# Three equal column chunks for the latent projection of a decoder layer

## The edit

`LAT_COLS` lists the first column and the width of each latent chunk. The sizes of the weight loads and splits, the layout of the weights in HBM, the width of the matmuls and of the copies all follow from it. There are still three chunks, 12 copies and 288 matmuls.

```diff
-LAT_COLS = [(0, 256), (256, 256), (512, 160)]
+LAT_COLS = [(0, 224), (224, 224), (448, 224)]
```

## The computation

```python
IN_SPLITS = (POOL_WIDTH, Q_LORA_RANK, KV_LORA_RANK, QK_ROPE_DIM, D_MODEL, D_MODEL)  # 512, 384, 256, 32, 1024, 1024
...
h = modulate(rms_norm(x, norm_mix[l]), mod[:, 1, 0], mod[:, 1, 1])
u_pool, q_lat, kv_lat, k_rope, g_pool, g_mla = jnp.split(h @ w_in[l], split_pts, axis=-1)
...
q = (rms_norm(q_lat, q_a_norm[l]) @ w_q_up[l]).reshape(B, S, N_HEADS, QK_HEAD_DIM)
kv = (rms_norm(kv_lat, kv_a_norm[l]) @ w_kv_up[l]).reshape(B, S, N_HEADS, QK_NOPE_DIM + V_HEAD_DIM)
```

## Baseline

| | |
|---|---|
| time, median of 3 runs | 1109.05 us (1107.43 to 1109.75) |
| the profiled execution's own time | 1108.44 us |
| its span | 1106.3 us |
| TensorE busy | 1061.5 us, 96% of the span |
| VectorE, ScalarE, GpSimd busy | 523.7, 368.3, 71.6 us |
| share of TensorE in the chain that ended last | 90% |
| latent projection, copies of its tiles | 412.33 to 435.62 us (starts) |

### Profiler output for the unedited kernel

How to read it: one execution, slowest core, us unless ns; L and a number is a source line. 1 busy time by engine, 2 the same in 40 slices (tenths; PEclk the granted TensorE clock), 3 DMA queues, 4 the chain that set the end, 5 groups by cost and what they waited for, 6 DMA issues and landing times.

```text
span 1106.3 us, 12576 instructions
## 1 busy us (share of the span) xinstructions
PE 1061.5 (96%) x4860; PEld 874.5 (79%) x4860; DVE 523.7 (47%) x669; ACT 368.3 (33%) x498; POOL 71.6 (6%) x58
## 2 busy tenths in 40 slices
PE   3999999999999979979999999979999999999998
PEld 2888888888888869768788887858888888888886
DVE  5765564655553262758565455363323333322221
ACT  6532223232121232564444443232322323221110
POOL 0000000000000000850100004200000000000000
PEclk9999999999999989999999999989999999999999
DMA  9764545454763212222121222313232222222222
GB/s 353 293 249 157 224 164 217 176 192 157 245 238 104 102 51 97 91 73 79 39 76 38 76 75 78 114 38 114 76 114 81 109 91 98 90 79 87 95 86 94
DMA packets 28874, 138.56 MB, mean 125 GB/s; under 512 B 3248, under 2 KB 3504, under 8 KB 20912
## 3 DMA queue, kind: packets, MB, share of 16 engines
q1 hardware_dynamic: 28848, 138.23, 34.9%
HBM read 136.12 MB, written 2.10 MB: 125 GB/s over the span
## 4 chain that ended last, share of the span: by engine, by line
PE 90%; POOL 3%; DVE 3%; ACT 2%; DMA 1%; issue 1%; SPq 1%; ACTq 0%; DVEq 0%; POOLq 0%
PE bank L433 29%; PE bank L434 28%; PE bank L435 28%; PE bank L676 2%; POOL window L1674 1%; DMA ada_first<-w_ada 1%; PE bank L691 1%; ACT w_hi L762 1%; POOL window L1679 1%; PE bank L664 1%; POOL u_pad L1680 1%; DVE w_lo L1098 1%; POOL h L1703 0%; PE bank L451 0%; DVE mvar L1306 0%
## 5 line engine op out<-in xcount | busy, mean ns | idle before, releaser
L433 PE MATMUL bank<-h_hi,w_hi 128*128 128x512 f32 x928 | 365.8, 394 | 6.4 <-DVE h_lo L1205 2.8
L435 PE MATMUL bank<-h_lo,w_hi 128*128 128x512 f32 x928 | 363.0, 391 | 0.0
L434 PE MATMUL bank<-h_hi,w_lo 128*128 128x512 f32 x928 | 363.0, 391 | 0.0
L1098 DVE TENSOR_TENSOR w_lo<-w_raw,w_hi 128x2048 fp32r<-128x2048 f32 (+3 forms) x96 | 198.6, 2068 | 172.7 <-ACT w_hi L762 172.5
L433 PEld LDWEIGHTS bank<-h_hi,w_hi 128*128 128x128 f32 x928 | 175.3, 189 | 47.2 <-issue 6.1
L762 ACT ACTIVATE w_hi<-w_raw 128x2048 fp32r<-128x2048 f32 (+3 forms) x96 | 164.6, 1715 | 124.4 <-PE bank L435 72.2
L435 PEld LDWEIGHTS bank<-h_lo,w_hi 128*128 128x128 f32 x928 | 175.3, 189 | 37.3
L434 PEld LDWEIGHTS bank<-h_hi,w_lo 128*128 128x128 f32 x928 | 175.4, 189 | 35.8
L433 PE MATMUL bank<-act_hi,w_hi 128*128 128x512 f32 x352 | 139.2, 396 | 0.0
L434 PE MATMUL bank<-act_hi,w_lo 128*128 128x512 f32 x352 | 139.2, 396 | 0.0
L435 PE MATMUL bank<-act_lo,w_hi 128*128 128x512 f32 x352 | 139.2, 396 | 0.0
(11 more groups left out here) (182 smaller groups left out, 891.5 us busy)
## 6 DMA issues: line engine op xcount, KB each, us to landing
w_raw<-w_ffn_in SPq DMA_DIRECT2D x41, 1024.0 KB, 4.8
ada_raw<-w_ada SPq DMA_DIRECT2D x56, 512.0 KB, 5.4
w_raw<-w_ffn_out SPq DMA_DIRECT2D x32, 704.0 KB, 4.0
w_raw<-w_mix SPq DMA_DIRECT2D x21, 1024.0 KB, 4.8
ada_first<-w_ada SPq DMA_DIRECT2D x16, 512.0 KB, 12.7
w_raw<-w_ffn_in SPq DMA_DIRECT2D x6, 512.0 KB, 12.8
x_tok<-x_rows SPq DMA_DIRECT2D x4, 512.0 KB, 6.8
x<-x_t SPq DMA_DIRECT2D x4, 512.0 KB, 5.6
```

The lines of the kernel that those rows point to most:

```text
L433: nc.tensor.matmul(dst, a_hi, b_hi, start=start, stop=False)
L434: nc.tensor.matmul(dst, a_lo, b_hi, start=False, stop=False)
L435: return nc.tensor.matmul(dst, a_hi, b_lo, start=False, stop=stop)
L1098: nc.vector.tensor_tensor(w_lo[slot][:, 0:size], w_raw[slot][:, 0:size], w_hi[slot][:, 0:size].bitcast(F32), ALU.subtract).then_inc(lo_don ...
```

## On the chip

The edit hardly moved the run time (-0.19%).

| | before | changed |
|---|---|---|
| time, median of 18 runs each | 1107.93 us (1106.63 to 1109.75) | 1105.98 us (1103.9 to 1109.47) |
| the profiled execution's own time | 1108.44 us | 1105.56 us |
| its span | 1106.3 us | 1103.4 us |
| first latent matmul to last latent copy, starts | 399.26 to 435.62, 36.36 us | 399.06 to 434.00, 34.94 us |

The ratio is 0.9981, 95% interval 0.9974 to 0.9989: 2.1 us faster, between 1.2 and 2.9 us (the ratio's distances from 1, times 1107.93). The latent projection itself became 1.42 us shorter in the trace.

A forecast was written before the change was run, and what follows sets the result against it. The prediction took TensorE to set the pace, its latent matmuls limited by a floor of about 0.112 us. Savings of 0.8 us (second chunk), 0 (third) and 0.5 us (first) made -1.3 us, 1107.7 us, range 1105.8 to 1110.0.

The forecast's parts named there:

- the count of 288 matmuls stays and only the pace counts: Latent projection: 96 matmuls per chunk whatever its width, 288 in all, so only the pace of one can change.
- 0.112 us is a floor on which 224 columns sit: Latent matmuls: below 256 columns something other than columns limits the pace, about 0.112 us each, at 224 columns too.
- the second chunk gives 0.8 us and the third nothing: Latent projection: 96 matmuls at 0.008 us less save 0.8 us in the second chunk; the third stays on the floor, 0.
- the first chunk's gain is 0.5 us: End of the first latent chunk, near 412.3 us: its successor's split weights, an eighth less of both halves, save 0.5 us.
- gains "about as much" in the first chunk: First latent chunk: TensorE, part of the time at the lower clock, should gain about the 0.5 us of the weight split.
- the larger third chunk's conversion costs 0.3 us more on ScalarE: Conversion for the last latent chunk: 0.3 us more on ScalarE and some on VectorE, in idle time.
- all behind is released by TensorE and moves with it: Behind the latent projection: everything is released by TensorE and moves with it, within the total of -1.3 us.
- The slower outcome: Latent matmuls: columns plus an unhidden weight load, 0.139 us at 224 columns, +6 us, 1115 us; slower by over 0.2%: 0.09.

## Looking back

### Why the prediction was right

The main cause of the measured gain is the pace of the latent matmuls. At the full clock a matmul that holds 128 columns stationary takes 0.112 us whether 160, 192 or 224 columns move (the floor), and 0.120 us when 256 move. Before, two of the three column chunks had 256 columns, and the third, with 160, sat on the floor with room left. With 224 in each, all three sit on the floor: 192 matmuls leave the pace of 256 and none is added to the other 96. The latent projection went from 36.36 to 34.94 us, 1.42 us less.

- That the count of 288 matmuls stays and only the pace counts: right. When the second chunk was repeated six times in both kernels, they took 1164.76 and 1159.44 us, 5.3 us apart where the pace makes 5.4. In the traces the projection itself was 5.2 us shorter, and none of it was given back behind it.
- That 0.112 us is a floor on which 224 columns sit: right, 2.68 us per tile of 24 matmuls. Widths of 160, 192 and 224 all ran at 0.112 us. With 64 stationary columns instead of 128 the 224 columns took 0.103 us and the 192 took 0.089 us, so the floor hangs on how many columns are stationary (or on the rows of the result, which were halved with them).
- That the second chunk gives 0.8 us and the third nothing: right, 0.80 us and -0.03 us.
- That the first chunk's gain is 0.5 us, set by the conversion of the second chunk's weights: the size was near (0.65 us), the reason was wrong, so on this wait the match is luck. The prediction took 412.3 us for the end of the first chunk before, but that is where the copies of its four token tiles start; the chunk ended at 413.41 us, 1.4 us behind the conversion. In the changed kernel the low half of the second chunk's weights was done at 409.32 + 2.02 = 411.34 us, and TensorE finished the first chunk only at 412.56; before it was 412.02 against 413.41. No conversion held TensorE up, in either kernel.
- That TensorE itself, part of the time at the lower clock, gains "about as much" in the first chunk: right in size, and this is what set the 0.65 us. The part at the lower clock gave nothing: the pace at 1.2 GHz is 0.213 us for 256 columns and 0.213 us for 224 (rows below). The 71 matmuls of the chunk at the full clock gave 71 x 0.0083 = 0.59 us, and the rest came at the first matmul and where the clock's return fell.
- That the larger third chunk's conversion costs 0.3 us more on ScalarE, in idle time: the idle time is right, the size was 0.44 us. It took 1.70 us on ScalarE where 160 columns took 1.26, and 2.02 us on VectorE against 1.49, and was done at 416.91 us, well before the chunk began at 423.28 us.
- That all behind is released by TensorE and moves with it: right. The changed kernel was 1.62 us ahead at its last latent copy (0.20 us from before the projection and the 1.42 us), and 1.61 us ahead at the first matmul behind the wait near 490 us (494.57 against 492.96).
- The slower outcome, columns plus a load that is no longer hidden, would have needed 0.139 us per matmul at 224 columns. It was 0.112.

The measured gain, 2.1 us, is above the forecast 1.3 us, but its interval (1.2 to 2.9 us) holds both the forecast and the 1.42 us of the trace. The time itself, 1105.98 us, came only just inside the stated range of 1105.8 to 1110.0 us. One reason is the starting point: the forecast took 1.3 us from 1109.05 us, the median of three runs, and 18 runs gave 1107.93 us.

What lies beyond 1.42 us wasn't pinned down. In the two profiled executions 1.0 us of it was how long the clock stayed at half behind a 4.3 us wait near 490 us. How long the clock is low in a whole run changes without any change of code, and the time goes with it: of 17 runs of the kernel before, taken with the experiments, the 8 with a mean granted clock of 0.988 took 1106.35 to 1108.36 us and the 8 with 0.986 took 1108.54 to 1109.55 us (the remaining one, with 0.939, took 1108.22 us and does not follow the pattern). Of the 18 runs of the changed kernel 9 had a mean clock of 0.989 and took 1103.9 to 1105.82 us, 7 had 0.987 or 0.988 and took 1106.14 to 1107.74 us, and 2 had 0.985 and took 1109.11 and 1109.47 us. The stretch near 495 us is not the only place for this: the traces of both kernels also show half clock near 400 and near 735 us, and with the wait near 490 us filled by 18 unneeded matmuls the ten runs of the kernel before still went from 1104.31 us (0.991) to 1109.54 us (0.986). Whether the changed kernel's shorter path meets the return of the clock at a better moment on average stays open: with the wait filled in both kernels the medians were 0.4 us and the means 1.1 us apart, too coarse to say.

### What to carry to other kernels

Read the pace of small matmuls as the distance between starts, for two widths: if it hardly changes, there is a floor. If the pace falls when fewer columns are held stationary, as here, the floor is not a cost of every matmul. The moving width should then be cut so that as many matmuls as possible sit at the widest size on it, none far under and none above. Equal chunks do this when the total is fixed, the count can't be lowered and their width is still on the floor, as 224 was here. A gain of one or two microseconds is smaller than the 3 us by which single runs of one kernel differed here, so look for it in the rows of its stage, or repeat the stage until it shows.

### What the runs showed of the hardware that was not expected

At the lower clock 224 columns gain nothing over 256. TensorE's timeline in the changed kernel where the granted clock goes from 0.50 to 1.00 (start us, modelled duration us):

```profile
403.87 0.41 PE L434 MATMUL bank<-w_hi,h_lo 128*128 128x224 f32 x1
404.08 0.40 PE L435 MATMUL bank<-w_lo,h_hi 128*128 128x224 f32 x1
404.30 0.30 PE L433 MATMUL bank<-w_hi,h_hi 128*128 128x224 f32 x1
404.44 0.27 PE L434 MATMUL bank<-w_hi,h_lo 128*128 128x224 f32 x1
404.55 0.27 PE L435 MATMUL bank<-w_lo,h_hi 128*128 128x224 f32 x1
```

The same place in the kernel before:

```profile
403.67 0.41 PE L435 MATMUL bank<-w_lo,h_hi 128*128 128x256 f32 x1
403.88 0.41 PE L433 MATMUL bank<-w_hi,h_hi 128*128 128x256 f32 x1
404.10 0.41 PE L434 MATMUL bank<-w_hi,h_lo 128*128 128x256 f32 x1
...
404.82 0.28 PE L435 MATMUL bank<-w_lo,h_hi 128*128 128x256 f32 x1
404.94 0.28 PE L433 MATMUL bank<-w_hi,h_hi 128*128 128x256 f32 x1
```

Starts are 0.21 to 0.22 us apart at 1.2 GHz for both widths, and 0.11 and 0.12 us apart at 2.4 GHz. With 64 stationary columns instead of 128, 256 moving ones are as far apart at 1.2 GHz:

```profile
403.24 0.42 PE L435 MATMUL bank<-w_lo,h_hi 128*64 128x256 f32 x1
403.45 0.41 PE L433 MATMUL bank<-w_hi,h_hi 128*64 128x256 f32 x1
```

So there 256 columns cost 0.213 us with 64 columns stationary as with 128. What holds 224 columns at the same pace was not tested.

At the full clock 256 columns are not free of the stationary load either. With 64 stationary columns their starts were 0.113 us apart, with 128 they are 0.120 us apart, though 0.120 us is above the floor of 0.112 us. So near the floor the two costs don't simply hide behind one another.

Filling a 4.3 us wait with 18 matmuls of 512 columns whose results nobody reads kept the clock at full and made the kernel before 0.2% faster (ratio 0.9980, 0.9966 to 0.9993), about as much as the change of widths itself. The kernel with equal chunks gained less from it: 1105.50 us against 1105.98 us.
